# The place of the norm's products, and the engine of six additions, in the up projection of an MLP

**Profiler page.** One profiled execution on the slowest core, in us unless ns is written; L12 is line 12 of the kernel. 1 busy time (PEld: TensorE's weight loads), 2 busy tenths in 40 slices (PEclk: granted clock), 3 DMA queues, 4 the chain that ended last, 5 costly groups with the idle time before them and its releaser, 6 DMA issues. The chain is left out here.

```text
span 2804.1 us, 56349 instructions
## 1 busy us (share of the span) xinstructions
PE 2683.0 (96%) x23298; PEld 2538.2 (91%) x23298; DVE 1722.4 (61%) x2427; ACT 971.1 (35%) x1622; POOL 911.9 (33%) x629
## 2 busy tenths in 40 slices
PE   6999999989899999999998999899999999999998
PEld 6989999879899999999997899767698999999998
DVE  6566666654943438888756666445449343488885
ACT  3122222221543344333413444333225334343333
POOL 2100000012344336656531101011134434366663
PEclk9999999999999999999999999999999999999999
DMA  4111111122233349666311001177322332586663
GB/s 109 45 53 54 55 55 56 54 87 62 89 119 103 110 142 301 184 212 202 96 32 46 26 29 41 51 288 281 123 98 78 106 109 96 182 287 196 192 198 114
DMA packets 369405, 333.75 MB, mean 119 GB/s; under 512 B 29360, under 2 KB 305632, under 8 KB 367104
## 3 DMA queue, kind: packets, MB, share of 16 engines
q1 hardware_dynamic: 331824, 269.33, 30.3%
q0 software_dynamic: 4608, 41.95, 3.9%
q10 hardware_dynamic: 32720, 18.76, 2.4%
HBM read 270.41 MB, written 59.57 MB: 118 GB/s over the span
## 5 line engine op out<-in xcount | busy, mean ns | idle before, releaser
L1747 POOL TENSOR_TENSOR d_lo<-d_raw,d_hi 128x512 fp32r<-128x512 f32 x224 | 408.4, 1844 | 273.3 <-ACT d_hi L1812 141.0
L1975 PE MATMUL G<-T_lo,wS_hi 128*128 128x262 f32 x768 | 219.7, 286 | 5.8 <-DVE T_lo L2112 5.8
L1739 POOL TENSOR_TENSOR wA_lo<-wA_raw,wA_hi 128x512 fp32r<-128x512 f32 x92 | 122.9, 1338 | 312.0 <-DVE wS_raw L2127 284.4
L1975 PE MATMUL G<-T_lo,d_hi 128*128 128x262 f32 x768 | 218.4, 284 | 0.0
L1975 PE MATMUL G<-T_hi,wS_lo 128*128 128x262 f32 x768 | 218.4, 284 | 0.0
L1975 PE MATMUL G<-T_hi,wS_hi 128*128 128x262 f32 x768 | 218.2, 284 | 0.0
L1975 PE MATMUL G<-T_hi,d_lo 128*128 128x262 f32 x768 | 218.2, 284 | 0.0
L1975 PE MATMUL G<-T_hi,d_hi 128*128 128x262 f32 x768 | 218.0, 284 | 0.0
L1812 ACT ACTIVATE d_hi<-d_raw 128x512 fp32r<-128x512 f32 x224 | 131.4, 621 | 208.7 <-DVE d_raw L2301 194.8
L233 PE MATMUL G<-h_x_lo,w_hi 128*128 128x350 f32 x768 | 178.5, 341 | 13.1 <-DVE h_x_lo L295 9.3
L1739 POOL TENSOR_TENSOR wS_lo<-wS_raw,wS_hi 128x512 fp32r<-128x512 f32 x128 | 168.3, 1337 | 56.9 <-ACT wS_hi L1780 56.9
(11 more groups left out here) (476 smaller groups left out, 8241.3 us busy)
## 6 DMA issues: line engine op xcount, KB each, us to landing
d_raw<-in_w_down SPq DMA_DIRECT2D x192, 256.0 KB, 3.5
kept_a<-ring SPq DMA_DIRECT2D x128, 262.0 KB, 2.8
T_raw<-kept_a SPq DMA_DIRECT2D x26, 1048.0 KB, 7.8
B_raw<-kept_a SPq DMA_DIRECT2D x24, 1048.0 KB, 6.2
wA_raw<-in_w_up SPq DMA_DIRECT2D x96, 256.0 KB, 3.3
d_spare<-in_w_down SPq DMA_DIRECT2D x64, 256.0 KB, 3.6
T_second<-kept_a SPq DMA_DIRECT2D x8, 1048.0 KB, 7.3
wS_raw<-in_w_up SPq DMA_DIRECT2D x32, 256.0 KB, 3.8
```

What stands on the lines that cost most here:

```text
L1739: nc.gpsimd.tensor_tensor(self.low_of(x, p)[:, :, :], self.w_raw[p % 2][x][:, :, :], self.w_hi[p % 2][x][:, :, :], ALU.subtract).then_inc( ...
L1747: nc.gpsimd.tensor_tensor(self.d_lo[n % D_SLOTS][:, :, :], self.d_raw[n % D_SLOTS][:, :, :], self.d_hi[n % D_SLOTS][:, :, :], ALU.subtract ...
L1975: last = nc.tensor.matmul(self.bank(slot, c), w[u][:, j, :], moving[v][:, j, c * QUARTER:(c + 1) * QUARTER], start=(first and j == 0 and ( ...
```

**Old kernel.**

- time, median of 3 runs: 2812.95 us (2807.03 to 2815.95)
- span of the profiled execution: 2804.1 us
- its own time: 2805.93 us
- PE busy: 2683.0 us (96%)
- DVE busy: 1722.4 us (61%)
- ACT busy: 971.1 us (35%)
- POOL busy: 911.9 us (33%)
- PE busy from 746.00 to 753.30 us (norm, first MLP): 5.50 of 7.30 us
- PE busy from 753.30 to 794.00 us (behind it): all the time

**Task.**

```python
def rmsnorm(x, g):
    xf = x.astype(jnp.float32)
    y = xf * lax.rsqrt(jnp.mean(xf * xf, axis=-1, keepdims=True) + EPS)
    return (y * g.astype(jnp.float32)).astype(x.dtype)

def sq_relu_mlp(x, w_up, w_down):
    h = jax.nn.relu(x @ w_up)
    return (h * h) @ w_down
...
    for layer in range(DEPTH):
        xn = rmsnorm(h, p["norm_mix"][layer])
        if layer < N_A_LAYERS:
            mix, s_new = hgrn2_mixer(xn, hg_state0[layer], ...)
        else:
            mix = mla_output(attend(q_lat, q_rope, pos, ckv, krope), p["w_uv"], p["w_o"][j])
        h = h + mix.astype(h.dtype)
        h = h + sq_relu_mlp(rmsnorm(h, p["norm_mlp"][layer]), p["w_up"][layer], p["w_down"][layer])
```

**Change tried.** The product by ones for the two halves goes from bank pair b to bank pair c, and from its place around P3 of pair 0 to a place behind P6 of pair 1 (first half) and behind P7 of pair 1 (second half); P7 of pair 1 comes ahead of P5, and P2 of pair 1 ahead of P3 of pair 0, as in all other pairs. The additions of the squares of the last three tiles (two halves each, six additions) go from VectorE to GpSimd, ahead of GpSimd's work on the weight S2 of pair 1. The order of work on ScalarE and VectorE is changed with it.

```diff
--- before.py
+++ after.py
@@ -1335,8 +1335,8 @@
 
     out = []
     for i in range(PAIRS + 1):
-        middle = (("P3", 1), ("P2", 0)) if i == 1 else (("P2", 0), ("P3", 1))
-        for e, lag in (("P1", 0), ("P4", 1), *middle, ("P6", 0), ("P5", 0), ("P7", 0)):
+        ends = (("P7", 0), ("P5", 0)) if i == 1 else (("P5", 0), ("P7", 0))
+        for e, lag in (("P1", 0), ("P4", 1), ("P2", 0), ("P3", 1), ("P6", 0), *ends):
             if 0 <= i - lag < PAIRS:
                 out.append((e, i - lag))
     return out
@@ -1733,6 +1733,13 @@
         k, nc = self.k, self.k.nc
         for p in range(PAIRS):
             for x in weight_order(p):
+                if p == 1 and x == "S2":
+                    for t in range(KD - 3, KD):
+                        for c in range(2):
+                            pool.wait_ge(self.sq_there, self.at("sq_there", SQUARE[t, c]))
+                            pool.wait_ge(self.sq_summed, self.at("sq_summed", SQUARE[t - 1, 1]))
+                            nc.gpsimd.tensor_tensor(self.total[:, c, :], self.total[:, c, :], self.squares_at(t, c),
+                                                    ALU.add).then_inc(self.sq_summed, 1)
                 pool.wait_ge(self.w_high, self.at("w_high", WEIGHT[x, p]))
                 if p != 1 or x not in self.second_lo:
                     pool.wait_ge(self.summed, self.at("summed", SUM["S2" if x == "A11" else "S4", p]))
@@ -1826,7 +1833,7 @@
 
         def root(c):
             act.wait_ge(self.norm_done, self.at("norm_done", c + 1))
-            nc.scalar.activation(self.sq[:, c, :].rearrange("p (c n) -> p c n", c=2), self.both("b"), ACT.Sqrt,
+            nc.scalar.activation(self.sq[:, c, :].rearrange("p (c n) -> p c n", c=2), self.both("c"), ACT.Sqrt,
                                  bias=k.eps[:, 0:1], scale=1.0 / D).then_inc(self.rooted, 1)
 
         for j in range(LAST_J):
@@ -1871,22 +1878,20 @@
         weight("A12", 1)
         squares(KD - 2)
         early("E3", "P7", 0)
-        for j in range(2):
+        for j in range(KH):
             high_22(j)
+        early("E1", "P1", 1)
         squares(KD - 1)
-        early("E1", "P1", 1)
-        for j in range(2, KH):
-            high_22(j)
-        root(0)
-        root(1)
         for x in WEIGHTS[2:]:
             weight(x, 1)
+        early("E2", "P6", 1)
+        root(0)
+        weight("A11", 2)
+        weight("A12", 2)
+        root(1)
+        early("E3", "P7", 1)
         square("C11", 0)
         square("C21", 0)
-        early("E2", "P6", 1)
-        weight("A11", 2)
-        weight("A12", 2)
-        early("E3", "P7", 1)
         square("C22", 0)
         square("C12", 0)
         square("C11", 1)
@@ -1982,7 +1987,7 @@
         def norm(c):
             for n in range(2):
                 at = c * HALF + n * QUARTER
-                last = nc.tensor.matmul(self.bank("b", n), k.ones[:, :], k.rstd[:, at:at + QUARTER],
+                last = nc.tensor.matmul(self.bank("c", n), k.ones[:, :], k.rstd[:, at:at + QUARTER],
                                         start=True, stop=True)
             last.then_inc(self.norm_done, 1)
 
@@ -1999,28 +2004,27 @@
                 product("P1", i, f"a{i % 2}", True)
                 pe.wait_ge(self.early_out, self.at("early_out", EARLY_OUT["E3", i - 1]))
                 product("P4", i - 1, f"a{(i - 1) % 2}")
-                if i == 1:
-                    pe.wait_ge(self.taken, self.at("taken", TAKEN["C11", 0]))
-                    pe.wait_ge(self.sq_summed, self.at("sq_summed", SQUARE[KD - 1, 1]))
-                    norm(0)
-                    pe.wait_ge(self.taken, self.at("taken", TAKEN["C22", 0]))
-                    product("P3", 0, "c")
-                    pe.wait_ge(self.rooted, self.at("rooted", 1))
-                    norm(1)
-                    pe.wait_ge(self.rooted, self.at("rooted", 2))
-                    product("P2", 1, "b", True)
-                else:
-                    pe.wait_ge(self.taken, self.at("taken", TAKEN["C11", i - 1]))
-                    product("P2", i, "b", True)
-                    pe.wait_ge(self.taken, self.at("taken", TAKEN["C22", i - 1]))
-                    product("P3", i - 1, "c")
+                pe.wait_ge(self.taken, self.at("taken", TAKEN["C11", i - 1]))
+                product("P2", i, "b", True)
+                pe.wait_ge(self.taken, self.at("taken", TAKEN["C22", i - 1]))
+                product("P3", i - 1, "c")
             pe.wait_ge(self.early_out, self.at("early_out", EARLY_OUT["E1", i]))
             product("P6", i, f"a{i % 2}")
             if i > 0:
                 pe.wait_ge(self.taken, self.at("taken", TAKEN["C12", i - 1]))
-            product("P5", i, "c", True)
-            pe.wait_ge(self.early_out, self.at("early_out", EARLY_OUT["E2", i]))
-            product("P7", i, f"a{i % 2}")
+            if i == 1:
+                pe.wait_ge(self.sq_summed, self.at("sq_summed", SQUARE[KD - 1, 1]))
+                norm(0)
+                pe.wait_ge(self.early_out, self.at("early_out", EARLY_OUT["E2", 1]))
+                product("P7", 1, "a1")
+                pe.wait_ge(self.rooted, self.at("rooted", 1))
+                norm(1)
+                pe.wait_ge(self.rooted, self.at("rooted", 2))
+                product("P5", 1, "c", True)
+            else:
+                product("P5", i, "c", True)
+                pe.wait_ge(self.early_out, self.at("early_out", EARLY_OUT["E2", i]))
+                product("P7", i, f"a{i % 2}")
         last = PAIRS - 1
         pe.wait_ge(self.early_out, self.at("early_out", EARLY_OUT["E3", last]))
         product("P4", last, f"a{last % 2}")
@@ -2226,21 +2230,21 @@
             self.low_x(dve, "T3", j)
         for j in range(KH):
             self.low_x(dve, "T4", j)
-        self.add_squares(dve, KD - 3)
-        self.add_squares(dve, KD - 2)
         add_early("C11", 0)
-        self.add_squares(dve, KD - 1)
+        dve.wait_ge(self.sq_there, self.at("sq_there", SQUARE[KD - 2, 1]))
+        for x in SUMS[:3]:
+            self.sum_weights(dve, x, 1)
+        dve.wait_ge(self.sq_summed, self.at("sq_summed", SQUARE[KD - 2, 1]))
         add_early("C22", 0)
         for j in range(KH):
             self.low_x(dve, "B22", j)
+        self.sum_weights(dve, "S4", 1)
+        add_early("C12", 0)
         for x in SUMS:
-            self.sum_weights(dve, x, 1)
+            self.sum_weights(dve, x, 2)
         inverse(0)
-        add_early("C12", 0)
         scale_sum("C11", 0)
         take("C21", 0)
-        for x in SUMS:
-            self.sum_weights(dve, x, 2)
         inverse(1)
         scale_sum("C22", 0)
         scale_sum("C12", 0)
```

**Forecast.** TensorE bounds the kernel, with only gaps around the norm counting. Per MLP 1.8 us gained, 1 to 2.5 us given back: nothing, give or take 2 us, perhaps 1 us from the slow stretch; 2812.5 us, between 2806 and 2819.

**Outcome.** The kernel needs nearly the same time, 0.31% more.

The changed kernel takes 2821.44 us (median of 19 runs), the kernel before, timed beside it, 2811.95 us (median of 19). The ratio is 1.0031 with a 95% interval of 1.0023 to 1.0039: slower by 8.7 us, by 6.5 to 11 us. One of the 19 executions of the changed kernel took 3263.14 us, at a granted clock of 0.84 where the others had 0.98 to 0.99, and the ratio leaves it out.

What follows compares the result with a forecast made beforehand.

Steps and rivals of the forecast that it cites:

- TensorE bounds the kernel and only its gaps count: Both MLPs: TensorE is always busy behind the norm, only gaps around it count; at the very best about 7 us.
- the wait for the squares: TensorE's wait for the last addition of squares, 1.78 us in the first MLP, 1.81 us in the second; gained per MLP.
- the wait for the root: TensorE's 0.79 us between the second norm product and P2; claimed to stay, ahead of P5, which now needs the norm's bank.
- additions on GpSimd cost VectorE more than a us each: VectorE's subtractions beside two GpSimd operations: six took 6.18 us instead of about 3.9, so each operation costs over 1 us.
- P3 would wait 0.5 to 1.5 us: P3 waits for parts of B22, which follow C22, taken behind the fourth addition near 747.5; P2 ends near 748.
- the slow stretch: Second MLP, right behind the norm: matmuls of 0.42 us instead of 0.28; some 1.6 us at best, perhaps 1 us gained.
- 0.5 to 1 us for P6: P6 waits that much more per MLP, as S4 follows B22's parts and GpSimd's part of S2 follows S4.
- The strongest way to slower: GpSimd and VectorE hinder each other through six additions; T4, C11, B22, S4 each 1 us late, 3 us per MLP.

**Why the prediction was wrong.**

The forecast was 2812.5 us, between 2806 and 2819, with no change as the likeliest; measured were 2821.44 us and a ratio of 1.0031. The main cause of the slowdown is that the six additions of squares in each MLP, put on GpSimd, block VectorE's operations with two operands in SBUF for about 1.2 us each, while VectorE is what TensorE waits for. Of the 8.0 us that the traces find lost, 4.8 us are lost between P1 of pair 1 and P1 of pair 2, and with nothing changed but the additions back on VectorE that stretch got 2.2 us shorter in each MLP, 4.3 us in all. The second cause, 3.2 us, is the late norm, which makes the loads of the weights of pair 3 late.

Either cause is enough for a slower kernel. With the additions alone on GpSimd and the norm at its old place the ratio was 1.0034, with the norm alone at its new place 1.0020, and with both 1.0031. With the norm at its new place and the additions left out, so that their work was gone too, it was 0.9993. (The low parts of T4 go into P4, those of B22 into P3; S1 to S4 are sums of weights, C11 to C22 quarters of the result.)

- That TensorE bounds the kernel and only its gaps count: right. The lost time is found in gaps of TensorE and in its slow clock behind one of them.
- That the wait for the squares (1.78 us) goes and the wait for the root (0.79 us) stays: right, to the hundredth in both MLPs.
- That additions on GpSimd cost VectorE more than a us each: right, and the measured size is 1.2 us (six subtractions took 8.44 us with four GpSimd operations beside them, 6.18 us with two, and undisturbed they would need 3.8 us).
- The step that failed first: that P3 would wait 0.5 to 1.5 us, because C22 waits for the fourth addition, near 747.5 us (at the forecast's own 1.5 us each from 740.7 us it would be 746.7 us). The fourth addition ended at 748.00 us, but C22 was taken at 750.18 us and P3 waited 3.06 us. The forecast let the additions end on time and applied their price to the subtractions for T4 only. It did not apply it to the three sums of weights that the change puts between C11 and C22, which took 4.62 us instead of 1.88 us, nor to the parts of B22. With the additions back on VectorE alone, the sums took 1.88 us and P3 waited 1.17 us, although VectorE had 3.9 us of additions more to do.
- That the slow stretch might go, for a us of gain: wrong. It followed P3's wait in both MLPs, the granted clock at half speed for about 3.4 us behind an idle time of 3.06 us, and P3 took 4.36 us in place of 3.17 us. It cost less than that, as P6 had to wait for GpSimd's part of S2 anyway: in the first MLP of two runs that differ from the changed kernel only in pair 2, P3 kept its full clock behind the same wait, P6 then waited 0.71 us, and the stretch was only 0.3 us shorter. The forecast 0.5 to 1 us for P6 is thus behind the slow P3, not beside it.
- The step that was missing: anything behind the norm. The forecast said that TensorE is busy all the time there in the kernel before, and gave that stretch no term. The roots come behind P6 and P7 now; the two reciprocals of 3.42 us start 10.4 and 4.8 us later, counted from P1 of pair 1, and behind them come the scaling, the squares on ScalarE, the stores that wait for the squares, and, behind those stores in SyncE's queue, the loads of the weights of pair 3. One of these loads, that of A22, also needs the buffer that ScalarE frees with A22's high part, which it makes behind those squares. TensorE then waited 1.28 and 1.26 us for C12. The wait is there without the additions (1.71 and 1.26 us) and with the additions on VectorE (2.64 and 1.51 us), and absent with the norm at its old place and the additions on GpSimd (20.59 and 20.52 us from P1 of pair 2 to P1 of pair 3, before the change 20.35 and 20.52 us). With the loads ahead of the stores and ScalarE's weights ahead of its squares it was gone, whereas ScalarE's order alone made it 3.41 and 4.33 us. Between these two runs only SyncE's order differs, and the ratio went from 1.0061 to 1.0020.
- The strongest way to slower, 3 us more in each MLP through the contention, 2819 us: the right mechanism for the first of the two causes, with 0.09 for a slowdown of over 0.3%. Around the norm it put 6 us where 4.8 us were lost, and it lacked the 3.2 us behind the norm.

What remains open: why putting the additions back on VectorE lengthened the wait in pair 2 (2.64 and 1.51 us, where the changed kernel has 1.28 and 1.26 us). In its first MLP the first of the four loads held SyncE for 1.39 us instead of 0.38 us, the fourth went out 9.8 us instead of 9.0 us behind P1 of pair 2, and landed in 4.9 us or more instead of 4.4 us; what made these slower is not shown. The norm's place was never changed without the order of ScalarE's and VectorE's work that goes with it. The timed ratios of the changed kernel, of the additions back on VectorE and of the additions alone on GpSimd have intervals that overlap, so what tells them apart are the stretches in the traces, one trace for each kernel.

**What to carry to other kernels.**

Moving an operation from VectorE to an idle GpSimd is no relief where VectorE works on pairs of SBUF operands meanwhile: here each addition saved VectorE 0.62 us and cost it 1.2 us where it met such work. Price the contention on every two-operand instruction in the stretch, also on those that are moved into it. When a producer moves later, follow it to the end of its chain, through the stores and the order of the DMA queue, before trusting that the stretch behind is busy: an in-order queue lets a late store hold up loads that have nothing to do with it.

**What the runs showed of the hardware.**

VectorE's sum of a PSUM and an SBUF operand took 0.69 us with GpSimd at work beside it, and the reciprocal with its one SBUF operand 3.42 us with GpSimd beside it (kernel before) and without (changed kernel); two-operand SBUF work of the same size lost 1.2 us for each GpSimd operation. TensorE's clock fell to half speed in the first MLP behind an idle time of 3.06 us in the changed kernel, but in two runs that are alike up to there, with 3.06 and 3.05 us ahead of the same product, it kept its full clock (P3 took 3.17 and 3.16 us), and in the kernel before it fell behind 1.81 us and not behind 1.78 us: the length of the gap alone does not settle it.
